# Router logits and token transposes woven into the last output panel, token halves made from an SBUF copy

## What was changed

In the last of the four output panels the router logits of the first twelve channel tiles, the product for the shift, and three token transposes run after the second weight chunk; three more transposes run after the third. The logits of tiles 12 and 13 run between the last columns of that panel, that of tile 14 right behind it, and that of tile 15 behind the sums for the norm, with the last two transposes after them. ScalarE copies each transposed block unscaled from PSUM to SBUF; the last two of these copies stand in its list ahead of the exponential of the router. Later ScalarE makes `tok_hi` from the SBUF copy in four pieces of 1024 columns, and VectorE makes `tok_lo` likewise, in place of eight pieces of 512 columns from PSUM. The four panels, a loop of two by two before, are written out. The list of semaphores gains two names (not shown).

```diff
@@ -247,9 +247,10 @@
 
         xg = [m_t, hl]
         prr_flat = proj_r[:, :, :].rearrange("p a t -> p (a t)")
-        tok_hi = [prr_flat[:, 2048 * tt:2048 * tt + 2048] for tt in range(2)]
-        tok_bank = (0, 1, 2, 4, 0, 1, 2, 4)
-        tok_lo = [arena_r[:, 4096:6144], spare_r[:, :]]
+        tok_hi = [arena_r[:, 4096:6144], spare_r[:, :]]
+        tok_lo = [prr_flat[:, 2048 * tt:2048 * tt + 2048] for tt in range(2)]
+        tok_raw = [pr_flat[:, 2048 * tt:2048 * tt + 2048] for tt in range(2)]
+        tok_bank = (0, 1, 2, 0, 1, 2, 0, 1)
         yg_hi = [prr_flat[:, 4096 + 1024 * i:4608 + 1024 * i] for i in range(2)]
         yg_lo = [prr_flat[:, 4608 + 1024 * i:5120 + 1024 * i] for i in range(2)]
         squares = hl
...
@@ -459,11 +460,13 @@
                     last = mm(PS[:, 7, c:c + 1], arow[:, c * P:(c + 1) * P], ones[:, 0:1])
                 last.then_inc(ada_turned, 1)
 
-            def columns_last(bank, slot, first, hi, lo):
+            def columns_last(bank, slot, first, hi, lo, weave=None):
 
                 pe.wait_ge(split_lo, first + 1)
                 high, low = w_hi[HIGH_OF[slot]], ring_r[:, slot]
                 for c in range(4):
+                    if weave:
+                        weave(c - 1)
                     o = PS[:, bank + c, 0:T]
                     for k in range(4):
                         kt = KT - 4 + k
...
@@ -762,16 +765,6 @@
                 merge_part(n)
 
             pe.wait_ge(br_used, START + 11)
-            with pe.Fori(0, 2) as i:
-                for h in range(2):
-                    if h:
-                        pe.wait_ge(br_used, START + 12)
-                    pe.wait_ge(out_used, i * (h + 1) + START)
-                    hi, lo = lambda kt: m_hi[:, kt, :], lambda kt: m_lo[:, kt, :]
-                    panel(4 * h, 4 * h, i * 8 + (52 + 4 * h), hi, lo, KT - 4, ready=lambda q: pe.wait_ge(operand_lo, 3 + q), spread=True)
-                    pe.wait_ge(operand_lo, 6)
-                    columns_last(4 * h, 4 * h + 3, i * 8 + (52 + 4 * h + 3), hi, lo)
-
             def router_logits(kt):
                 for tt in range(2):
                     last = mm(PS[:, 3, tt * EXPERTS:(tt + 1) * EXPERTS], x_res[:, kt, tt * P:(tt + 1) * P], gained[:, kt, :],
...
@@ -780,25 +773,52 @@
 
             def turn_tokens(w):
                 q, tt = w // 2, w % 2
-                if w >= 4:
-                    pe.wait_ge(tok_split, w - 3)
+                if w >= 3:
+                    pe.wait_ge(ft_copied, w - 2)
                 for k in range(4):
                     last = pe.transpose(PS[:, tok_bank[w], k * P:(k + 1) * P], x_res[:, 4 * q + k, tt * P:(tt + 1) * P], ident)
                 last.then_inc(ft_mm, 1)
 
-            pe.wait_ge(shift_ready, 1)
-            pe.wait_ge(out_used, START + 3)
-            for kt in range(12):
-                router_logits(kt)
+            def weave_router(q):
+
+                if q == 1:
+                    pe.wait_ge(shift_ready, 1)
+                    pe.wait_ge(out_used, START + 3)
+                    for kt in range(12):
+                        router_logits(kt)
+                    mm(PS[:, 3, 64:80], ones, shift_sum, start=False, stop=True, skip_group_check=True)
+                    for w in range(3):
+                        turn_tokens(w)
+                if q == 2:
+                    for w in range(3, 6):
+                        turn_tokens(w)
+
+            def column_logits(c):
+
+                if c >= 1:
+                    pe.wait_ge(residual_ready, c)
+                    router_logits(11 + c)
+
+            for p in range(4):
+                h = p % 2
+                if p == 1:
+                    pe.wait_ge(br_used, START + 12)
+                if p >= 2:
+                    pe.wait_ge(out_used, START + p - 1)
+                hi, lo = lambda kt: m_hi[:, kt, :], lambda kt: m_lo[:, kt, :]
+                panel(4 * h, 4 * h, 52 + 4 * p, hi, lo, KT - 4, ready=lambda q: pe.wait_ge(operand_lo, 3 + q), spread=True,
+                      weave=weave_router if p == 3 else None)
+                pe.wait_ge(operand_lo, 6)
+                columns_last(4 * h, 4 * h + 3, 52 + 4 * p + 3, hi, lo, weave=column_logits if p == 3 else None)
+
+            column_logits(3)
             pe.wait_ge(sq2_ready, 1)
-            mm(PS[:, 5, 128:144], ones, shift_sum)
             for tt in range(2):
                 last = mm(PS[:, 5, 144 + tt:145 + tt], sqsum[:, tt * P:(tt + 1) * P], ones[:, 0:1])
             last.then_inc(norm2_mm, 1)
-            for kt in range(12, KT):
-                last = router_logits(kt)
-            last.then_inc(router_mm, 1)
-            for w in range(6):
+            pe.wait_ge(residual_ready, 4)
+            router_logits(15).then_inc(router_mm, 1)
+            for w in range(6, 8):
                 turn_tokens(w)
             pe.wait_ge(pick_ready, 1)
 
...
@@ -808,8 +828,6 @@
             mm(PS[:, 5, 16:32], con_("before"), chosen[1], start=False, stop=True)
             mm(PS[:, 5, 32:48], ones, chosen[0], start=True, stop=False)
             mm(PS[:, 5, 32:48], ones, chosen[1], start=False, stop=True).then_inc(rank_mm, 1)
-            turn_tokens(6)
-            turn_tokens(7)
 
 
 
...
@@ -840,8 +858,8 @@
                 last.then_inc(acc_mm, 1)
 
             for v in range(8):
-                if v % 2 == 0:
-                    pe.wait_ge(tok_split, v + 2)
+                if v % 4 == 0:
+                    pe.wait_ge(tok_split, v // 2 + 2)
                 gather(0, v if v >= 2 else None, v)
             pe.wait_ge(acc_done, START + 8)
             pe.wait_ge(route_ready, 1)
...
@@ -1188,20 +1206,28 @@
                 act.wait_ge(ring_in[slot], (T_OUT + 1 + i // RING) * 16)
                 act.wait_ge(ring_out, T_OUT * RING + split_waits(i)[2])
                 f(w_hi[HIGH_OF[slot]], ring[:, slot], ACT.Copy).then_inc(split_hi, 1)
+
+            def tokens_copy(w):
+                q, tt = w // 2, w % 2
+                act.wait_ge(ft_mm, w + 1)
+                f(tok_raw[tt][:, q * 512:(q + 1) * 512], PS[:, tok_bank[w], :], ACT.Copy).then_inc(ft_copied, 1)
+
+            for w in range(6):
+                tokens_copy(w)
             act.wait_ge(norm2_mm, 1)
             f(row_root, PS[:, 5, 144:146], ACT.Sqrt, bias=con_("eps"), scale=1.0 / D).then_inc(norm2_root, 1)
             f(small[:, 228:229], con_("eps"), ACT.Exp)
 
-            def tokens_copy(w):
-                q, tt = w // 2, w % 2
-                act.wait_ge(ft_mm, w + 1)
-                f(tok_hi[tt][:, q * 512:(q + 1) * 512], PS[:, tok_bank[w], :], ACT.Copy, scale=row_root[:, tt:tt + 1]).then_inc(ft_copied, 1)
-
+            for w in range(6, 8):
+                tokens_copy(w)
             act.wait_ge(router_arg, 1)
             f(rt[:, 96:128], rt[:, 64:96], ACT.Exp).then_inc(router_exp, 1)
             act.wait_ge(root_ready, 1)
-            for w in range(8):
-                tokens_copy(w)
+            act.wait_ge(ft_copied, 8)
+            for half in range(2):
+                for tt in range(2):
+                    cols = slice(1024 * half, 1024 * half + 1024)
+                    f(tok_hi[tt][:, cols], tok_raw[tt][:, cols], ACT.Copy, scale=row_root[:, tt:tt + 1]).then_inc(tok_high, 1)
             act.wait_ge(route_ready, 1)
             nr = act.value_load(rounds_i[0:1, 0:1], min_val=1, max_val=MAX_ROUNDS)
 
...
@@ -1679,7 +1705,11 @@
                         split(52 + 4 * p + 5, (4 * p + 5) % RING)
                     ins = dve.scalar_tensor_tensor(out=x, in0=PS[:, 4 * (p % 2) + c, 0:T],
                                                    scalar=mod[:, 2 * KT + kt, 0:1], in1=x, op0=ALU.mult, op1=ALU.add)
-                    step.done(ins)
+                    if p < 3:
+                        step.done(ins)
+                    else:
+                        ins.then_inc(residual_ready, 1)
+                        dve.wait_ge(residual_ready, c + 1)
                     if c == 3:
                         dve.tensor_copy(small[:, 176:177], small[:, 8:9]).then_inc(out_used, 1)
                     step.done(dve.tensor_tensor(sqn, x, x, ALU.mult))
...
@@ -1690,12 +1720,12 @@
             dve.reciprocal(row_root, row_root).then_inc(root_ready, 1)
             dve.wait_ge(root_ready, 1)
             dve.wait_ge(router_mm, 1)
-            step.done(dve.tensor_tensor(base, PS[:, 5, 128:144], par_("router_b"), ALU.add))
+            step.done(dve.tensor_tensor(base, PS[:, 3, 64:80], par_("router_b"), ALU.add))
 
             def token_low(w):
-                tt, cols = w % 2, slice(w // 2 * 512, w // 2 * 512 + 512)
-                dve.wait_ge(ft_copied, w + 1)
-                dve.scalar_tensor_tensor(out=tok_lo[tt][:, cols], in0=PS[:, tok_bank[w], :], scalar=row_root[:, tt:tt + 1],
+                tt, cols = w % 2, slice(w // 2 * 1024, w // 2 * 1024 + 1024)
+                dve.wait_ge(tok_high, w + 1)
```

(13 more changed lines are left out.)

## The computation

```python
def rmsnorm(x, g):
    xf = x.astype(F32)
    y = xf * lax.rsqrt(jnp.mean(xf * xf, axis=-1, keepdims=True) + EPS)
    return (y * g.astype(F32)).astype(x.dtype)

def modulate(x, shift, scale):
    return x * (1.0 + scale) + shift

# merge_branches ends with the output projection
return m @ w_o

x_lat = x_lat + ml[2] * merge_branches(o_att, o_hy, o_lru, gate_l, *br_p)
fl = modulate(rmsnorm(x_lat, g_ffn[l]), ml[3], ml[4]).reshape(B * N, D)
x_lat = x_lat + ml[5] * moe_ffn(fl, *moe_p).reshape(B, N, D)

# moe_ffn: 16 experts in 4 groups, the best group, then the top 2 in it
scores = jax.nn.softmax((h @ router_w).astype(F32) + router_b.astype(F32), axis=-1)
...
for e in range(N_EXPERTS):
    act = jax.nn.silu(h @ w_gate[e]) * (h @ w_up[e])
    y = y + combine[:, e:e + 1].astype(h.dtype) * (act @ w_down[e])
```

## Baseline

| what | value |
|---|---|
| profiled execution, its own time | 1465.37 us |
| its span in the profile | 1463.1 us |
| busy in the span: PE, DVE, ACT | 94%, 51%, 28% |
| last matmul of the last output panel begins | 934.84 us |
| VectorE begins to pick the experts (base of the logits) | 944.97 us |
| VectorE begins the first `token_low` | 951.41 us |
| first `gather` matmul begins | 959.48 us |
| last `gathered` of the first eight begins (two operations, 0.99 us) | 971.72 us |
| first expert matmul begins | 974.48 us |
| first reload of an expert slot is issued | 979.82 us |

### Profiler output for the unedited kernel

The page is one execution under the profiler, slowest core; times in us unless marked ns, Lnnn a source line. Parts: engine busy times, 40 slices in busy tenths (PEclk is TensorE's granted clock), DMA queues, the critical chain, the costliest instruction groups (busy, mean ns, idle before and its releaser), DMA issues.

```text
span 1463.1 us, 21785 instructions
## 1 busy us (share of the span) xinstructions
PE 1374.2 (94%) x8910; PEld 1004.8 (69%) x8910; DVE 743.5 (51%) x1235; ACT 408.9 (28%) x428; POOL 0.2 (0%) x4
## 2 busy tenths in 40 slices
PE   5898998999999999999999999989999979998986
PEld 1365776788888889999999999954444433443433
DVE  4654356865666646666776776452242241222315
ACT  2442256654432233332433333201001000000001
POOL 0000000000000000000000000000000000000000
PEclk7899999999999999999999999979999999999999
DMA  9988555665653378867777685319999999999992
GB/s 360 422 329 364 219 212 219 231 230 230 231 219 109 107 275 357 304 243 271 273 262 279 233 345 181 136 72 421 421 421 421 421 419 421 421 420 422 422 420 107
DMA packets 59566, 434.17 MB, mean 297 GB/s; under 512 B 6624, under 2 KB 6688, under 8 KB 7456
## 3 DMA queue, kind: packets, MB, share of 16 engines
q1 hardware_dynamic: 58176, 421.55, 72.5%
q10 hardware_dynamic: 1312, 11.50, 1.9%
HBM read 430.93 MB, written 2.10 MB: 296 GB/s over the span
## 4 chain that ended last, share of the span: by engine, by line
PE 79%; DMA 9%; DVE 7%; ACT 3%; issue 2%; SPq 0%; DVEq 0%; ACTq 0%
PE ps L428 78%; DMA ring<-w_exp 5%; DMA ring<-w_ada 2%; DMA lru_m<-w_exp 2%; DVE ring_r L1312 1%; DVE kvx L1819 1%; ACT arena L1070 0%; PE ps L650 0%; PE ps L451 0%; DVE kvx L1847 0%; DVE arena L1414 0%; DVE spec L1775 0%; DVE arena L1411 0%; DVE arena L1412 0%; ACT proj_r L1220 0%
## 5 line engine op out<-in xcount | busy, mean ns | idle before, releaser
L428 PE MATMUL ps<-norm_x_r,ring_r 128*128 128x256 f32 x1408 | 404.8, 288 | 7.9 <-ACT proj L1122 6.9
L428 PEld LDWEIGHTS ps<-norm_x_r,ring_r 128*128 128x128 f32 x1408 | 270.9, 192 | 12.4 <-ACT proj L1122 8.6
L428 PE MATMUL ps<-norm_x_r,arena_r 128*128 128x256 f32 (+1 forms) x1120 | 235.3, 289 | 0.0
L428 PEld LDWEIGHTS ps<-norm_x_r,arena_r 128*128 128x128 f32 x1120 | 183.7, 192 | 2.4
L1566 DVE TENSOR_TENSOR ring_r<-ring,arena_r 128x2048 fp32r<-128x2048 f32 x52 | 118.9, 2290 | 107.8 <-ACT arena_r L1141 93.9
L428 PE MATMUL ps<-norm_x_r,spare_r 128*128 128x256 f32 x736 | 139.9, 283 | 0.0
L1141 ACT ACTIVATE arena_r<-ring 128x2048 fp32r<-128x2048 f32 x42 | 80.3, 1914 | 150.0 <-PE ps L428 142.7
L428 PE MATMUL ps<-ring,arena 128*64 128x512 f32 x512 | 116.0, 597 | 5.9 <-ACT arena L1216 5.4
L428 PEld LDWEIGHTS ps<-norm_x_r,spare_r 128*128 128x128 f32 x736 | 117.0, 192 | 0.6 <-issue 0.5
L428 PE MATMUL ps<-arena_r,proj_r 128*128 128x256 f32 (+1 forms) x576 | 109.4, 298 | 4.8 <-DVE kvx L1819 4.8
L428 PEld LDWEIGHTS ps<-arena_r,proj_r 128*128 128x128 f32 x576 | 86.6, 193 | 27.4 <-issue 19.5
(11 more groups left out here) (291 smaller groups left out, 2158.7 us busy)
## 6 DMA issues: line engine op xcount, KB each, us to landing
ring<-w_exp SPq DMA_DIRECT2D x128, 1024.0 KB, 21.5
ring<-w_in SPq DMA_DIRECT2D x80, 1024.0 KB, 4.9
ring<-w_ada SPq DMA_DIRECT2D x72, 1024.0 KB, 9.6
norm_x<-w_exp SPq DMA_DIRECT2D x32, 1024.0 KB, 19.0
ring<-w_br SPq DMA_DIRECT2D x16, 1024.0 KB, 4.8
ring<-w_out SPq DMA_DIRECT2D x16, 1024.0 KB, 4.8
con<-w_exp SPq DMA_DIRECT2D x16, 1024.0 KB, 20.0
lru_m<-w_exp SPq DMA_DIRECT2D x16, 1024.0 KB, 22.0
```

What stands on the lines that cost most here:

```text
L428: return pe.matmul(o, l, r, start=start, stop=stop, **kw)
```

## On the chip

Run time stayed within half a per cent, up by 0.30%.

The changed kernel takes 1469.67 us (median of 8 runs, 1467.26 to 1474.35) against 1465.07 us (8 runs, 1463.98 to 1466.25) for the kernel before: ratio 1.0030, 95% interval 1.0020 to 1.0041, or 4.6 us slower. The time lies inside the range forecast, near its upper end; the outcome is the "slower by over 0.2%" that was given 0.36, not the "within 0.2%" that was given 0.47.

A forecast was written before the change was run, and what follows sets the result against it. It took an unsaturated chain from last panel to gathers to set when the expert weight stream, full at 421 GB/s, restarts. Terms +2.7 + 1.1 - 2.3 = +1.5 us, plus 0.5 for the clock, gave 1467.1 us, range 1463.0 to 1470.5.

The forecast's parts named there:

- The term for the clock: Inside the last panel: PE at half speed slows dense matmuls behind the weave, perhaps 2.5 us, somewhat under even odds; 0.5 counted.
- That the end moves with the first expert matmul: Expert stage: the weight stream restarts only when the first expert chunk is used, so the end moves as that matmul (974.48 us).
- The exposed work on the way to the pick: Last panel to pick: nine microseconds of PE work enter the panel; VectorE starts picking at about 947.6, 2.7 us later.
- the 24 transposes at full clock: PE work entering the last panel: 24 token transposes take about 2.5 us at full clock.
- The wait for the last squares: Behind the last panel: the norm's sums wait for the last square, about 2 us, which logits covered before.
- The router's exponential behind two copies: ScalarE's list: two raw copies, 0.61 us each, ahead of the exponential behind a table load delay it by 1.1 us.
- The gain behind the pick: Pick to first gather: fewer transposes and low pieces bring the first gather 2.3 us earlier for the same pick start.
- gathers as long as before: The gathers behind rank: they stay as long, because VectorE paces them.
- the case of a gain of 6 us: Chain behind the pick: 6 us shorter if gathers run without VectorE's pauses at full clock; then 1461.5 us; no chance given.

## Afterwards

### Why the prediction was right and wrong

The kernel became 4.6 us slower (1465.07 to 1469.67 us). The forecast was 2.0 us slower, 1467.1 us, with a time within 0.2% of the kernel before as the likeliest case (0.47, against 0.36 for over 0.2% slower). The direction and the range held. The term for the clock was sized too small, and that is what took the change beyond 0.2%.

**The main cause is TensorE's clock inside the last panel.** The change puts 50 small matmuls of the router and 12 transposes in one stretch between dense weight chunks. PE was busy without a pause, yet the granted clock fell from full (2.4 GHz) to half (1.2 GHz) about 4 us into that stretch. It stayed there for 6.8 us, over the rest of the logits, the transposes (2.80 us where twelve others took 1.47) and the first dense matmuls behind them (0.21 us apart instead of 0.12). That is 3.4 us on a path with no slack: the panel ended 12.25 us later than before. With the same work in pieces of at most 1.3 us, between groups of twelve dense matmuls, the clock stayed full, the panel ended 8.86 us later than before, and the kernel came to +1.0 us (ratio 1.0007, 0.9997 to 1.0017).

The prediction named this mechanism and priced it at 2.5 us, at somewhat under even odds. That makes somewhat over 1 us, yet it put only 0.5 us into its sum and gave no reason; it was 3.4 us in the trace. The row that warned of it stood in the profile of the kernel before: logits of the same form ran at half speed at the end of a stretch of them (16 in 3.57 us against 48 in 5.43). There the low clock fell on light work and on waits behind it; in the panel it falls on dense work.

The Trainium skill, page "TensorE: Matmul & The Clock Gate", Part 1, says that the default state is the throttled one and that activity releases it. The trace agrees on the two levels, a granted clock of 0.50 and of 1.00. But here the clock fell in a stretch in which the records show PE 100% busy.

**That the end moves with the first expert matmul: right.** The stream of expert weights ran at 421 GB/s before and after. From a common instruction ahead of the change the first expert matmul came 4.83 us later, the first reload 4.51 us, the end of the span 4.10 us. What gave back the last 0.4 us was not looked into.

**The exposed work on the way to the pick: right apart from the clock.** The forecast was that the panel would end 9.1 us later and the pick begin 2.7 us later. With the clock full (small pieces) it was 8.86 and 1.99 us. The forecast took 2.5 us for the 24 transposes at full clock, from 16 that took 3.22 us at what it read as the lower clock; the clock in those 3.22 us was 0.59 on the mean, and at full clock twelve take 1.47 us, so 24 take 2.9 us. The wait for the last squares was there as forecast: PE idled 1.46 us for it, a wait that logits had covered. As changed, the pick began 5.39 us later: these 1.99 and 3.4 us for the clock.

**The router's exponential behind two copies: right, at 0.9 us and not 1.1.** VectorE waited 1.16 us for it in place of 0.29; with the exponential put ahead of the copies the wait was 0.29 again and the first reload came 0.87 us earlier.

**The gain behind the pick: right up to the first gather, not behind it.** The forecast was 2.3 us, with gathers as long as before. From the picks to the first gather 2.26 us were gained (+6.24 to +3.98). With the token path changed and nothing woven in, rank came 2.1 us earlier. But 0.86 us went back by the last result of the gathers. VectorE has two low parts of 1.28 us between its results where three of 0.74 us stood, which makes 0.34 us, and it waits twice for a gather, 0.47 us each, where it waited once. The gathers got no faster either, so the case of a gain of 6 us that the prediction allowed for did not come: their first 5 us still ran at a granted clock of 0.5. Why the second wait appears was not tested; it is there in every trace with the larger token pieces, and in that of the kernel before it is not.

The sum as measured: 1.99 + 3.40 (clock) + 0.85 (exponential) - 2.26 (token path up to the first gather) + 0.86 (gathers) = +4.84 us at the last result of the gathers. The first 16 expert matmuls ran 0.3 us shorter (5.01 us against 5.35), which leaves +4.5 us at the first reload. The token path by itself, with nothing woven in, came to -1.2 us (ratio 0.9992, 0.9983 to 1.0001); the woven work was not run without the new token path.

### What to carry to other kernels

Light TensorE work woven into a dense stretch is not free filler. Look in the profile at what the granted clock did where that work stood before, and if it fell, weave in small pieces with dense groups between them: here pieces of at most 1.3 us between groups of 1.44 us kept the clock full. And work moved ahead of a serial chain helps only if the chain's start does not move back with it: here nine microseconds went into a panel that PE bounds, and what they had covered, a wait for the last squares, came into the open.

### What the runs showed of the hardware

The granted clock can fall while the records show PE 100% busy. It did so in the stretch of small router matmuls and transposes of the changed kernel; the same instructions in short pieces did not bring it down, in either of two traces. The kernel before has such a stretch behind its last panel, and there it fell too:

```profile
940.00:945.00 5.00, 5.00 (x28) 5.00 (x28) 0.20 (x2) 1.75 (x3) 0.00 (x0) 0.55 0.01 3
```

The clock also differs far from the change. Windows of the kernel before, and then of the changed kernel, of the same early stage, where PE pauses for weights (1.65 and 1.41 us before):

```profile
120.00:130.00 10.00, 8.60 (x35) 4.91 (x32) 2.08 (x5) 0.60 (x1) 0.00 (x0) 0.66 1.01 424
```

```profile
120.00:130.00 10.00, 8.59 (x49) 6.00 (x42) 4.53 (x13) 2.42 (x6) 0.00 (x0) 1.00 1.01 425
```

The clock was 0.66 there in the traces of the kernel before and of the token path alone, and 1.00 in the three traces with woven work, though the code up to there is the same in all five; the latter reach the anchor 1.7 to 3.3 us earlier (885.00 to 885.84 against 887.54 and 888.25). The stretch from 20 to 40 us differs in the same way (0.50 and 0.70 before, 0.73 and 0.76 in the changed kernel). One trace of each kernel can't tell chance from a lasting difference. It does show why the two spans, only 2.4 us apart, understate what the seam lost.

The mean granted clock of every execution says more. In the kernel before its median is 0.973, and 3 of 27 executions reach 0.976. In the changed kernel it is 0.974 (none of 8), with the token path alone 0.973 (2 of 11), with small pieces 0.975 (5 of 11), and with small pieces and the exponential ahead of the copies 0.978 (8 of 11). Those 8 took 1462.16 to 1463.68 us, the other 3 of that kernel 1465.42 to 1466.99 us. So its higher clock is not the luck of one trace, and it goes with the shorter times; it may be why that kernel came out 1.6 us faster than the kernel before (ratio 0.9989) while its seam was 0.58 us slower. In which stages the other executions gained it, and why more of them did, stays open.
